# Second block's mixing stage reordered by token tile, and the start's roots and first weights reordered

### Which function is being tuned?

```python
def first_block(x, meta_tokens, norm1_g, w_in, ...):
    h = jnp.concatenate([meta, x], axis=1)
    h = h + hybrid_mixer(rmsnorm(h, norm1_g), w_in, ...)       # begins with rmsnorm(h) @ w_in
    h = h + peer_ffn(rmsnorm(h, norm2_g), w_peer_q, ...)       # 128 gathered experts per token
    return rmsnorm(h, norm_f_g)[:, N_META:]

def second_block(x, ...):
    h = jnp.concatenate([meta, x], axis=1)                     # 272 tokens
    z = rmsnorm_2(h, g_pre_mix) @ w_in
    q, k, v, xr, yr = jnp.split(z, split_at, axis=-1)          # 512, 128, 128, 512, 512 columns
    attn = sliding_window_attention_with_sinks(q, k, v, sinks) # window 128, blocks of 128 queries
    xr = causal_depthwise_conv(xr, conv_w, conv_b)             # 4 taps along the tokens
    # rg_lru: r, i = sigmoid(xr @ w_a + b_a), sigmoid(xr @ w_x + b_x); a = exp(-8 r softplus(-lam))
    #         hr[t] = a[t] hr[t-1] + sqrt(1 - a[t]^2) i[t] xr[t]
    hr = rg_lru(xr, w_a, b_a, w_x, b_x, lam)
    rec = gelu(yr) * hr
    mix = jnp.concatenate([attn, rec], axis=-1) @ w_out
    h = h + rmsnorm_2(mix, g_post_mix)
    f = jnp.square(jax.nn.relu(rmsnorm_2(h, g_pre_ffn) @ w_ff1)) @ w_ff2
    return (h + rmsnorm_2(f, g_post_ffn))[:, N_META:]
```

### What was edited?

For the second mixer, the convolution, gates, root, scan and gelu product are cut by tile: part 0 is the meta tokens and tile 0, part 1 is tile 1, whose scan starts from the last column of part 0. Tile 0's convolution moves into four of the last expert steps, its first scores ahead of the last expert product, its gates ahead of tile 1's turn, and its turns and values between tile 1's projections. The output product of a tile is cut into two halves of 512 columns and starts with the recurrent rows; tile 0's first half goes ahead of tile 1's turns, and the second half behind them. Buffers and banks are laid out anew for it. At the start, the table with the root is loaded first, each tile's root follows its squares, the first block of w_in comes in two transfers, and its split is made in four parts of 4 row chunks by 256 columns, one high part ahead of the rows' split of tile 1 and the others behind it.

```diff
--- before.py
+++ after.py
@@ -102,6 +102,7 @@
 PJ_LAST = 20
 GR_SPLIT = {5: (0, 1), 6: (2, 3)}
 W_HELD = 4
+FIRST = ((0, 0), (4, 0), (0, 2 * P), (4, 2 * P))
 
 
 def w_in_step(bi):
@@ -110,6 +111,7 @@
 
 
 NORM3_FROM, EARLY_FROM, EARLY_PACE = 158, 176, 5
+CONV_ROWS = (247, 249, 251, 253)
 
 
 def proj2_plan(first):
...
         natM = at(24.25, [D])
         lr = at(8.5, [4, TOK])
         li = at(12.75, [4, TOK])
-        lt = at(4, [4, TOK])
+        lrr = at(17, [4, META + P])
+        nat1 = at(0, [D])
         uFh, uFl = at(28, [KD, SEQ], R32), at(36, [KD, SEQ], R32)
         uF = at(36, [KD, SEQ])
         lm = at(46, [4, TOK])
 
         wbd = row[:, 0:1024].rearrange("p (g c n) -> p g c n", g=2, c=4)
         mask2 = row[:, 1024:1536].rearrange("p (t n) -> p t n", t=2)
-        mixT2 = at(52, [KD, SEQ])
+        mixT2_of = [uT[:, :, 0:P], at(52, [KD, P])]
+        PART = [(0, META + P), (META + P, TOK)]
...
         def proj2_bank(n):
 
-            return n % 8 if n < 10 else n - 6
+            return n % 4 if n < 10 else n - 6
+
+        def lru_bank(t, c):
+
+            return ps((2, 4)[t] + c)
+
+        def score2_bank(u, kv):
+
+            return ps((0, 6, 0, 2)[u] + kv)
...
-                sp_q.dma_start(blk(q % W_HELD, [KD, W_COLS]), block_of(w_in, i * W_COLS)).then_inc(S(f"w_in_loaded{q}"), 16)
+                if q == 0:
+                    for half in range(2):
+                        ks = slice(4 * half, 4 * half + 4)
+                        sp_q.dma_start(blk(0, [KD, W_COLS])[:, ks, :], block_of(w_in, i * W_COLS)[:, ks, :])\
+                            .then_inc(S(("w_in_loaded0", "w_in_rest0")[half]), 16)
+                else:
+                    sp_q.dma_start(blk(q % W_HELD, [KD, W_COLS]), block_of(w_in, i * W_COLS)).then_inc(S(f"w_in_loaded{q}"), 16)
...
+            nc.scalar.preload_act_table_set("sqrt_and_others")
+            act.wait_ge(S("eps_ready"), 1)
 
             for t in range(3):
                 n = ROWS[t]
                 src = h[:, t, :] if t < 2 else hM[0:META, :]
                 act.wait_ge(S(f"h_loaded{t}"), 16)
                 link(nc.scalar.activation(nat[0:n, t, :], src, ACT.Square, accum_out=stat[0:n, t:t + 1]))
-            act.wait_ge(S("eps_ready"), 1)
-            for t in range(3):
-                n = ROWS[t]
                 nc.scalar.activation(stat[0:n, 3 + t:4 + t], stat[0:n, t:t + 1], ACT.Sqrt, scale=1.0 / D,
                                      bias=epsc[0:n, :]).then_inc(S("rms_ready"), 1)
...
+            def first_high(part):
+
+                k0, c0 = FIRST[part]
+                act.wait_ge(S(("w_in_loaded0", "w_in_rest0")[k0 // 4]), 16)
+                nc.scalar.activation(w_slice(W_HELD, 0, W_COLS, R32)[:, k0:k0 + 4, c0:c0 + 2 * P],
+                                     w_slice(0, 0, W_COLS)[:, k0:k0 + 4, c0:c0 + 2 * P], ACT.Copy)\
+                    .then_inc(S("w_in_high"), 1)
+
             def in_high(q, cs=range(4)):
 
                 if q >= 2:
@@ -612,12 +637,15 @@
                     nc.scalar.activation(in_chunk(q, c, True), in_chunk(q, c, False, F32), ACT.Copy)\
                         .then_inc(S("w_in_high"), 1)
 
-            in_high(0)
             for j in range(6):
+                if j == 2:
+                    first_high(0)
                 act.wait_ge(S("hnT_ready"), j + 1)
                 t, k0 = j // 2, 4 * (j % 2)
                 cs = slice(COL0[t], COL0[t] + ROWS[t])
                 nc.scalar.activation(hnTh[:, k0:k0 + 4, cs], hnT[:, k0:k0 + 4, cs], ACT.Copy).then_inc(S("hnT_high"), 1)
+            for part in range(1, 4):
+                first_high(part)
             act.wait_ge(S("narrow_loaded"), 32)
             nc.scalar.activation(wlasth, wlast[:, :, :], ACT.Copy).then_inc(S("hnT_high"), 1)
             in_high(1)
...
+            nc.scalar.preload_act_table_set("sqrt_and_others")
             sum_root(1)
             final_root(1)
...
+            def lru_gates(t):
+                a, e = PART[t]
+                for c in range(4):
+                    act.wait_ge(S("lru_made"), 4 * t + c + 1)
+                    b = lru_bank(t, c)
+                    nc.scalar.activation(lr[:, c, a:e], b[:, 0:e - a], ACT.Sigmoid, bias=col[:, C_BA + c:C_BA + c + 1])
+                    nc.scalar.activation(li[:, c, a:e], b[:, 256:256 + e - a], ACT.Sigmoid,
+                                         bias=col[:, C_BX + c:C_BX + c + 1]).then_inc(S("sig_made"), 1)
+                act.wait_ge(S("sig_made"), 4 * t + 4)
+                act.wait_ge(S("lam_ready"), 2)
+                for c in range(4):
+                    nc.scalar.activation(lm[:, c, a:e], lr[:, c, a:e], ACT.Tanh, scale=stat[:, 52 + c:53 + c])
+                    nc.scalar.activation(lr[:, c, a:e], lr[:, c, a:e], ACT.Exp, scale=stat[:, 56 + c:57 + c])\
+                        .then_inc(S("a_made"), 1)
+
+            def lru_root(t):
+                a, e = PART[t]
+                act.wait_ge(S("m2_made"), t + 1)
+                nc.scalar.activation(lm[:, :, a:e], lm[:, :, a:e], ACT.Sqrt).then_inc(S("root_made"), 1)
+
+            lru_gates(0)
+            att_exps(0)
+            att_exps(1)
+            lru_root(0)
+            act.wait_ge(S("evac0"), len(PJ0))
+            nc.scalar.activation(geluy[:, :, 0:P], geluy[:, :, 0:P], ACT.Gelu_apprx_tanh).then_inc(S("evac2_a"), 1)
             for c in range(4):
                 evac2("q", c)
-
-            for c in range(4):
-                act.wait_ge(S("lru_made"), c + 1)
-                b2 = pairs[c % 2]
-                nc.scalar.activation(lr[:, c, :], b2[:, 0:TOK], ACT.Sigmoid, bias=col[:, C_BA + c:C_BA + c + 1])
-                nc.scalar.activation(li[:, c, :], b2[:, 512:512 + TOK], ACT.Sigmoid, bias=col[:, C_BX + c:C_BX + c + 1])\
-                    .then_inc(S("sig_made"), 1)
-            act.wait_ge(S("sig_made"), 4)
-            act.wait_ge(S("lam_ready"), 2)
-            for c in range(4):
-                nc.scalar.activation(lm[:, c, :], lr[:, c, :], ACT.Tanh, scale=stat[:, 52 + c:53 + c])
-                nc.scalar.activation(lr[:, c, :], lr[:, c, :], ACT.Exp, scale=stat[:, 56 + c:57 + c]).then_inc(S("a_made"), 1)
-            att_exps(0)
-            att_exps(1)
-            act.wait_ge(S("evac0"), len(PJ0))
-            nc.scalar.activation(geluy[:, :, 0:P], geluy[:, :, 0:P], ACT.Gelu_apprx_tanh).then_inc(S("gelu0_made"), 1)
+            lru_gates(1)
+            att_exps(2)
+            att_exps(3)
+            lru_root(1)
             for c in range(4):
                 evac2("yr", c)
-            act.wait_ge(S("m2_made"), 1)
-            nc.scalar.activation(lm[:, :, :], lm[:, :, :], ACT.Sqrt).then_inc(S("root_made"), 1)
-            att_exps(2)
-            att_exps(3)
 
...
+            act.wait_ge(S("rec_ready"), 2)
...
-            in_low(0, [0])
+            def first_low(part):
+
+                k0, c0 = FIRST[part]
+                dve.wait_ge(S("w_in_high"), part + 1)
+                nc.vector.tensor_tensor(w_slice(0, 0, W_COLS, R32)[:, k0:k0 + 4, c0:c0 + 2 * P],
+                                        w_slice(0, 0, W_COLS)[:, k0:k0 + 4, c0:c0 + 2 * P],
+                                        w_slice(W_HELD, 0, W_COLS, R32)[:, k0:k0 + 4, c0:c0 + 2 * P],
+                                        ALU.subtract).then_inc(S("w_in_split"), 1)
+
             for j in range(6):
                 dve.wait_ge(S("hnT_high"), j + 1)
                 t, k0 = j // 2, 4 * (j % 2)
                 cs = slice(COL0[t], COL0[t] + ROWS[t])
                 nc.vector.tensor_tensor(hnTl[:, k0:k0 + 4, cs], hnT[:, k0:k0 + 4, cs], hnTh[:, k0:k0 + 4, cs],
                                         ALU.subtract).then_inc(S("hnT_split"), 1)
-            in_low(0, range(1, 4))
+            for part in range(4):
+                first_low(part)
             dve.wait_ge(S("hnT_high"), 7)
...
+                    if r in CONV_ROWS:
+                        dve.wait_ge(S("evac0"), CHUNKS_LRU)
+                        conv(0, CONV_ROWS.index(r))
+            dve.wait_ge(S("mask2_ready"), 4)
+            att_scores(0)
             add_experts(1)
             final_norm(1)
...
+            def tile_conv(c):
+                evac2("xr", c)
+                dve.wait_ge(S("evac2_v"), c + 1)
+                conv(1, c)
+
+            def lru_norm(t):
+                a, e = PART[t]
+                dve.wait_ge(S("a_made"), 4 * t + 4)
+                link(nc.vector.tensor_tensor(lrr[:, :, 0:e - a], lr[:, :, a:e], lr[:, :, a:e], ALU.mult))
+                nc.vector.scalar_tensor_tensor(out=lm[:, :, a:e], in0=lrr[:, :, 0:e - a], scalar=1.0, in1=lm[:, :, a:e],
+                                               op0=ALU.add, op1=ALU.mult).then_inc(S("m2_made"), 1)
+
+            def lru_inputs(t):
+                a, e = PART[t]
+                link(nc.vector.tensor_tensor(li[:, :, a:e], li[:, :, a:e], xc[:, :, a:e], ALU.mult))
+
+            def lru_scan(t):
+                a, e = PART[t]
```

(278 more changed lines are left out.)

64 lines of the change are left out of this document (8 added, 56 removed).

### Where does the old version spend its time?

The page is one execution under the profiler, slowest core; times in us unless marked ns, Lnnn a source line. Parts: engine busy times, 40 slices in busy tenths (PEclk is TensorE's granted clock), DMA queues, the critical chain, the costliest instruction groups (busy, mean ns, idle before and its releaser), DMA issues.

```text
span 1211.6 us, 12980 instructions
## 1 busy us (share of the span) xinstructions
PE 1044.3 (86%) x4248; PEld 641.9 (53%) x4248; DVE 692.1 (57%) x1558; ACT 543.4 (45%) x1333; POOL 501.4 (41%) x555
## 2 busy tenths in 40 slices
PE   4989897799978968996578898888987887999996
PEld 4767657344433323552123344443437645998995
DVE  5332334887676656486467666665444654744743
ACT  5333333778444444354347434444332723534542
POOL 1000101766777776777457777776760000000000
PEclk9988798999999999999878999999997888999998
DMA  9522220999999999999999999999995310445520
GB/s 356 188 70 70 70 87 28 393 386 386 389 406 409 409 406 409 410 409 400 403 409 402 408 410 409 409 410 407 387 345 188 139 38 33 166 182 208 179 99 35
DMA packets 105390, 343.67 MB, mean 284 GB/s; under 512 B 10112, under 2 KB 10128, under 8 KB 105200
## 3 DMA queue, kind: packets, MB, share of 16 engines
q0 software_dynamic: 73856, 268.73, 56.2%
q1 hardware_dynamic: 31472, 74.17, 16.6%
HBM read 341.82 MB, written 1.05 MB: 283 GB/s over the span
## 4 chain that ended last, share of the span: by engine, by line
PE 44%; DMA 25%; POOL 11%; DVE 7%; ACT 7%; issue 6%; SPq 0%; POOLq 0%; DVEq 0%; ACTq 0%
DMA wblk<-in_expert_u,small 24%; PE banks L1669 12%; PE banks L1909 8%; PE banks L1654 8%; PE banks L2044 8%; POOL wblk L527 6%; POOL wblk L521 5%; DVE wblk L1328 3%; PE banks L2001 3%; PE banks L1898 2%; PE banks L1821 1%; PE banks L1804 1%; PE banks L1618 1%; ACT L773 1%; ACT area L778 1%
## 5 line engine op out<-in xcount | busy, mean ns | idle before, releaser
L1909 PE MATMUL banks<-wblk,area 128*128 128x512 f32 x1024 | 513.7, 633 | 100.9 <-ACT area L778 89.5
L1328 DVE SCALAR_TENSOR_TENSOR wblk<-wblk,banks 128x1024 f32<-128x1024 f32 x256 | 312.4, 1220 | 241.8 <-DMA wblk<-in_expert_u,small 241.5
L1909 PEld LDWEIGHTS banks<-wblk,area 128*128 128x128 f32 x1024 | 185.0, 196 | 344.3 <-ACT area L778 184.9
L527 POOL DMA_INDIRECT wblk<-in_expert_v,small x256 | 241.6, 944 | 126.1 <-PE banks L1909 68.5
L521 POOL DMA_INDIRECT wblk<-in_expert_u,small x256 | 242.4, 947 | 118.1 <-issue 65.6
L773 ACT ACTIVATE small<-small 128x1 f32<-128x1 f32 x256 | 51.6, 202 | 329.8 <-DVE wblk L1328 329.3
L778 ACT ACTIVATE area<-ident,small 128x128 f32<-128x128 f32 x256 | 102.8, 401 | 8.4
L2044 PE MATMUL banks<-area_r 128*128 128x256 f32 x512 | 93.6, 286 | 2.2 <-DVE area_r L1559 2.2
L1669 PE MATMUL banks<-wblk_r,area_r 128*128 128x512 f32 x384 | 87.8, 389 | 0.0
L2044 PEld LDWEIGHTS banks<-area_r 128*128 128x128 f32 x512 | 81.1, 194 | 2.8 <-DVE area_r L1559 2.6
L1669 PEld LDWEIGHTS banks<-wblk_r,area_r 128*128 128x128 f32 x384 | 71.8, 188 | 14.7
(11 more groups left out here) (290 smaller groups left out, 1223.9 us busy)
## 6 DMA issues: line engine op xcount, KB each, us to landing
wblk<-in_w_ff SPq DMA_DIRECT2D x16, 2048.0 KB, 8.4
wblk<-in_w_in SPq DMA_DIRECT2D x8, 2048.0 KB, 12.2
wblk<-in_w_out SPq DMA_DIRECT2D x4, 2048.0 KB, 8.1
wblk<-in_w_peer_q SPq DMA_DIRECT2D x3, 2048.0 KB, 8.0
wblk<-in_expert_u,small POOLq DMA_INDIRECT x256, 9.7
wblk<-in_expert_v,small POOLq DMA_INDIRECT x256, 9.6
area<-in_w_in SPq DMA_DIRECT2D x1, 3072.0 KB, 50.2
row<-in_rows SPq DMA_DIRECT2D x1, 2564.0 KB, 21.4
```

The costliest lines, as they stand in the source:

```text
L527: nc.gpsimd.indirect_dma_start(out=vring[r % RING], out_offset=None, in_=expert_v, in_offset=bass.IndirectOffsetOnAxis(ap=uidx[:, u % 3, k ...
L1328: nc.vector.scalar_tensor_tensor(out=uring[r % RING], in0=uring[r % RING], scalar=1.0, in1=dot_banks(u // HEADS)[:, :], op0=ALU.mult, op1= ...
L1909: ins = nc.tensor.matmul(pairs[t][:, 512 * half:512 * half + 512], diag_of[t][:, r % DIAGS, :], vring[r % RING][:, 512 * half:512 * half + ...
```

### How long did it take before?

| | us |
|---|---|
| median of 3 runs | 1212.88 |
| lowest, highest | 1211.46, 1218.29 |
| the profiled execution | 1213.36 |
| its span in the profile | 1211.6 |
| PE busy | 1044.3 (86%) |
| DVE busy | 692.1 (57%) |
| ACT busy | 543.4 (45%) |
| POOL busy | 501.4 (41%) |
| mean granted clock of PE | 0.941 |

### What did the forecast say?

The path to the end was taken to change at the start, where PE's products wait behind the rows' split, and in the second mixer, PE-bound in all but its middle. 4 + 16 = 20 us gained, to 1193 us, range 1187 to 1203.

### Did it help?

The edit saved 1.0% of the run time.

| | before | changed |
|---|---|---|
| median | 1213.63 us (4 runs) | 1199.19 us (4 runs) |
| lowest, highest | 1211.46, 1218.29 | 1198.57, 1204.39 |
| the profiled execution | 1213.36 | 1204.39 |
| its span | 1211.6 | 1202.7 |

The ratio is 0.9897 with a 95% interval of 0.9873 to 0.9920: 12.5 us less, between 9.7 and 15.4. The profiled execution is the slowest of the changed kernel's four, so its span shows 8.9 us of the gain only. A second profiled execution, among the experiments, is used beside it.

What follows compares the result with a forecast made beforehand.

Steps and rivals of the forecast that it cites:

- The start's term: Kernel start: rows split ahead of most weights (about 2.9 us) and a 1.28 us table load leaves; 4 us gained.
- The mixer's: Second mixer: waiting, low clock and a table load go, less new gaps and more operation starts; net 16 us gained.
- The table load between the last roots: Second mixer: another table load leaves the last roots, 1.28 us gained.
- Low clock over the first output product: Mixer's output products: the first took 16.52 us, the second 13.97; 2.5 us of low clock go.
- Gates and scores of tile 0 into the wait for tile 1's norm: Second mixer: some 3 us of PE work on tile 0 move into PE's wait for tile 1's norm.
- Twelve us of waiting would go: Mixer, 952 to 974.22: of 22 us PE must work about 10; 12 go as tile 0's chain runs beside tile 1's projections.
- New gaps of some 3 us: Second mixer: tile 1's turns and DVE's waits between short steps leave new gaps, a loss of some 3 us.
- The way in which it could have ended slower: Mixer: tile 0's turns, met before DVE has divided, stall projections and halve the clock; 1220 us, chance of slower 0.02.

Runs made afterwards that it cites:

- A second profiled execution: The changed kernel, unaltered, measured once more as partner of the other experiments on the same chip: 1202.55 against 1213.95 us before, ratio 0.9902.

### Why the prediction landed in its range but set the gain too high

The forecast was 1193 us from 1212.88, a gain of 20 us: 4 from the start and 16 from the second mixer. The kernel took 1199.19 against 1213.63, and 1202.55 against 1213.95 in a second measurement: 12.5 and 11.9 us. That is inside the range of 1187 to 1203. The start's term was near. The mixer's was too large: 16 us were forecast, and 6.9 were measured with its changes alone (8.2 in that execution's trace). That the total stayed in the range is owed to the width of the range, as the largest term of the sum missed.

**The main cause of the gain is the mixer's new order.** With the start put back to its old form and only the mixer changed, the kernel was 6.9 us faster than before (ratio 0.9943, 0.9927 to 0.9960); the traces put the time from the last gathered row to the end of the output products at 96 us instead of 104.4, in each of three executions with the new order. The other 2.9 us are the start's (ratio 0.9976, 0.9959 to 0.9993, with the start's changes alone).

**The start: right, and 4 us was near.** The claim was that splitting the rows before most of the first weights, and leaving out a 1.28 us table load, brings the first products about 4 us forward. They began at 16.17 to 16.66 us in five traces with the new start, against 19.83 and 20.41 in the two with the old one, and 2.9 us arrived at the end. In the first pair of traces this looked lost, as the first gather of experts came at 208.77 instead of 207.09. A second execution of the same program had it at 203.83, and the difference arises between 100 and 130 us, where the granted clock of TensorE was 0.65 against 0.85 at the same busy time. A pair of single traces can't judge 3 us in this kernel; timed rounds could.

**The table load between the last roots: right.** From the last row to tile 1's first projection it took 13.86 us before and 12.59 after, 1.27 us less, the length of one load (1.28 us); with the start's changes alone, which leave this load in place, it took 13.87. The Trainium skill, "ScalarE: Activation LUTs", section "What ACT_TABLE_LOAD costs", gives 1283 ns for the load, and with a drain about 2.66 us for each switch. This trace agrees with the first figure and shows no such drain: the instruction ahead of the load began at 910.71 and took 0.19, the load began at 910.91, and the root followed at 912.20. Only the load's length left the path.

**Low clock over the first output product: right.** It took 16.52 us with its beginning at half clock, and takes two halves of 7.03 us, 14.06 together; 2.5 us had been forecast.

**Gates and scores of tile 0 into the wait for tile 1's norm: right.** They are 2.12 us of gate products and twice 0.76 us of scores, 3.6 us where 3 had been forecast; one of the two units of scores went a little earlier still, ahead of the last expert product.

**Twelve us of waiting would go: this is the step that failed.** The forecast took the 22.22 us between 952 and 974.22, set the work in them at 10 us, and called the rest waiting. But TensorE was busy for 15.74 us of them by the profile, and idle for 6.5. The 10 us had no row behind them; the same scores, turns and values take some 9 us where they run at full clock and with 128 rows. Most of the difference is tile 0's values in the kernel before:

```profile
960.34 7.64 PE L1669 MATMUL banks<-wblk,area 16*128 16x128 f32 x32
```

With all their products over 128 rows these 32 records take 3.74 us. Overlap removes waiting, but not the slowness of work that is slow by itself, and the new order carried the values along: they took 8.75 us. Over the whole stretch from tile 1's projections to the end of the output products the idle time went from 7.34 us to 5.16, so 2.2 us less, where the forecast's 12 less 3 for new gaps made 9. The forecast also put at nothing what low clock costs the projections in their new places: 4.42 us for 32 of them and 3.00 for 16, where 3.74 and 1.95 are their times at full clock, 1.7 us together.

**Why these values are slow is settled in part: the products over 16 rows among them bring it.** Half of the 32 records multiply 16 rows (the meta tokens), the other half 128, in turn. With the same number of instructions, all over 128 rows, the added rows of the value tile zero, the granted clock stayed at 1.00, the 32 records took 3.74 us instead of 8.75, and the kernel ran at 1195.06 us against 1214.81 (ratio 0.9845, 0.9820 to 0.9871), some 6 us better than the changed kernel. The idle time of 3.08 us ahead of them was untouched. With that idle time taken away instead, and the 16 rows kept, the clock still fell to 0.50 inside the values, after 8 us of unbroken work at 1.00, and they took 8.90 us. So the rows bring the fall, and not the pause. Padding took away two things at once, though: the small row count, and the change between 16 and 128 rows at every second record. At full clock the change is the likelier cause of the slowness, as the records over 128 rows were as slow in the mixed group as those over 16 (326 and 321 ns, against 276 with all at 128), and four products over 16 rows in a row, in the first block of the kernel before, were not slow (229 ns apart for 272 columns, against 111 for 128 columns). Which of the two brings down the clock isn't shown. The Trainium skill, "TensorE: Matmul & The Clock Gate", Part 1, says that the clock is set by how busy the engine has recently been. The profile's busy time can't bear that out here: it counts 4.00 of 4.00 us while the clock fell, but the windows hold 19 and then 12 records of products, against 38 or 39 with all rows at 128. Whether TensorE was really at work all that time, the profile, which models the ends of products, doesn't show.

**New gaps of some 3 us: too small.** They were 5.0 us: 3.06 for tile 0's second turn, which waits for a copy that VectorE does only behind the fourth convolution, 1.54 between tile 1's two turns, and 0.45 ahead of its scores. From about the end of the longest of them the clock was at 0.50 for some 3 us. With the second turn behind two more projections the first gap and its low clock went and the mixer was 2.8 us shorter; the whole kernel's gain by that (ratios 0.9877 and 0.9890) could not be told from the changed kernel's 0.9897 and 0.9902.

**The way in which it could have ended slower** was that tile 1's projections stall behind tile 0's turns and the clock halves over them. That is what happened on a small scale: 3.06 us of stall, and some 1.5 us lost to low clock over the turn (1.87 us instead of 1.04) and the projections behind it (4.42 instead of 3.74). The stall had another reason than the one given, which was that VectorE had not divided yet: the second turn waited for VectorE to copy the first one's result. It wasn't near the size of the gain.

What stays open: why the clock between 100 and 130 us, where products over 16, 64 and 128 rows also follow each other, differs between executions of one program (0.65 and 0.85), whether few rows or the change of row count bring the clock down, and why, and whether the difference between 9.8 us (the two parts alone, added) and 12 us (together) is real, for which the intervals are too wide.

### What carries over to other kernels?

Before pricing an overlap, split the stretch into idle time and busy time by the profile and price the two apart: only the idle time can be filled, and busy time at a low granted clock comes along to the new place unless its cause is removed. Look there for products over few rows among products over 128. Padding them with zero rows up to 128 cost no instruction here and gave 6 us, nearly as much as the whole reordering of the mixer (6.9 us).

### What did the runs show of the hardware that was not expected?

- A group in which products over 16 and over 128 rows take turns, with no idle time inside, brought the granted clock from 1.00 to 0.50: 3.9 and 5.3 us after it began in the two profiled executions of the changed kernel, 3.7 us with no idle time ahead either, and 5.4 us in the kernel before (965.7 us, begun at 960.3). With all products over 128 rows it stayed at 1.00.
- The group is also slow at full clock: 21 records in 4.00 us at a clock of 0.97, against 39 records in 4.00 us at 1.00 with all over 128 rows and the same 128 columns. Both kinds of record are equally slow in it, 321 ns over 16 rows and 326 over 128, against 276.
- The same program reached its first gather at 203.83 us and at 208.77 us, with granted clocks of 0.85 and 0.65 between 100 and 130 us.
